# Input projections of a hybrid decoder layer: plain fp32 products in place of split fp32r ones, taken tile by tile

## The chip, the core and the metric

The kernel runs on one core of a Trainium2 chip. Times are microseconds on the device for the whole program. The comparison is between medians of several executions; profiles are of one execution each. TensorE is the matrix engine (its weight loads are listed apart), VectorE (DVE), ScalarE (ACT), GpSimd (POOL) and SyncE (SP, which here only issues transfers) are the others.

## What is computed

One decoder layer for 512 tokens of width 1024, all in fp32:

```python
xn = rms_norm(h, ln1[l])
proj = xn @ w_in[l]          # 1024 x 2840
c_h, c_b, c_c, q, kc, vc, ksl, vsl, kwn, vwn, g = jnp.split(proj, SPLIT_POINTS, axis=-1)
conv_out = c_b * short_conv(c_c * c_h, conv_w[l])
kc_c = compress_blocks(r(kc), cmp_pos_k[l], cmp_k_w1[l], cmp_k_w2[l])   # gelu(blocks @ w1) @ w2
vc_c = compress_blocks(r(vc), cmp_pos_v[l], cmp_v_w1[l], cmp_v_w2[l])
gates = jax.nn.sigmoid(g)
attn_out = nsa(q, kc_c, vc_c, ksl, vsl, kwn, vwn, gates)
mix = jnp.concatenate([rms_norm(conv_out, gn_conv[l]), rms_norm(attn_out, gn_attn[l])], axis=-1)
h = h + mix @ w_out[l]
h = h + peer(rms_norm(h, ln2[l]), ...)   # 8 heads x top 16 of 16384 experts, rows gathered from memory
```

and a final RMS norm. The compression layer has 62 blocks (two groups of 31), 2048 inputs and 256 hidden units.

## The kernel before

The 512 tokens are four tiles of 128. The program has two parts. The first computes the input projections for all four tiles, the convolution, the compression of keys and values, and then attention, output product, expert queries and the first top-k lists of tile 0 alone. The second part goes through 4 x 128 gathers of expert rows (8 KB for each of 128 partitions, line 805, issued by GpSimd), four to a group; for each, VectorE forms dot products (L1707) against the token rows that TensorE spread into PSUM (L1321), and TensorE adds up the values (L1304). Work of the next tile is laid between the gathers. Its order is written out by hand in plans (`first_plan`, `second_plan`, `later_plan`, `conv_plan`): lists of steps per engine and gap, which each engine runs in order. `AHEAD` is the part ahead of the first gather; in it the pieces of the convolution alternate with attention steps of tile 0. Every engine runs its own program strictly in order, and semaphores tie them.

Weights come in pieces of 128 x 1024 fp32 (512 KB), in the order of `STREAM1`, into the `stream` buffer of four slots; SyncE issues all such transfers in one queue. A piece of `channels` is a 1024 x 128 block of weights.

Start: the four tiles of x are squared and summed by ScalarE (L826), multiplied by ln1 on VectorE (L1392), all four scale factors are computed at once by a Newton chain (`rstd`), the tiles are scaled, transposed by TensorE (L1047, eight 128x128 transposes a tile), and split: `xn_hi` is an fp32r copy made by ScalarE (L844), `xn_lo` the difference made by VectorE (L1411). Each weight piece is split in the same way by `split_hi` (L835) and `split_lo` (L1404) into one of three buffer pairs. TensorE waits for the low parts of all of x, and then adds three fp32r products for each product (high x high, high x low, low x high):

```python
parts = ((0, 0), (0, 1), (1, 0))
for c in range(DC):
    for a, b in parts:
        ins = nc.tensor.matmul(banks[:, use % 2, :], w[a][:, c, :], xn[b][:, c, :], ...)
```

in `channels` (L1058: kc, vc, ks, kw, q0 to q3, then twelve pieces h, c, b of the convolution, 512 token columns each), `tokens` (L1069: v for tile after tile, tokens as the stationary side, 256 columns) and for the gates (L1092: 24 weight columns stationary, 512 token columns). The gates then go through an exponential on ScalarE (L866), four transposes (L1039) and VectorE. `hidden` (L1107) is the first compression layer, plain fp32, with the 62 blocks as stationary side and 256 weight columns moving; its result is transposed by L1131. The output product (L1253, yc and ya) and the expert queries (L1273) are plain fp32 products in both kernels.

## Time and profile before

| | |
|---|---|
| three executions | 1646.33, 1651.02, 1650.82 us; median 1650.82 |
| profiled execution | 1649.21 us, span from first to last instruction 1647.5 us |
| busy, share of the span | TensorE 75%, its weight loads 40%, VectorE 71%, ScalarE 23%, GpSimd 30% |
| instructions | TensorE 6076, VectorE 3216, ScalarE 1109, GpSimd 539 |
| transfers | 593.48 MB, 360 GB/s over the span; 536.90 MB of them gathers |
| mean granted TensorE clock | 0.831 of full speed |

Records of matrix products overlap: a record's duration contains the latency through the array, so the cost of one in a stream is the distance between starts. A weight load has a record of its own. Busy shares are averages over parts with different limits, so the rows below are cut by stretch.

### The profile page before, as it was taken

The numbers are of one execution on the slowest core, as the hardware profiler recorded it, in microseconds if no ns is written. First come the engines' busy times: TensorE is split into PE (matmuls) and PEld (weight loads), VectorE is DVE, ScalarE is ACT, GpSimd is POOL, SyncE is SP. The second block draws the span as 40 slices with busy tenths as digits, with TensorE's granted clock in tenths as the row PEclk, the third lists the DMA queues.
The fourth block names the chain that finished last, engine by engine and source line by source line (L and its number), as shares of the span: only waits on it lengthen the run. The fifth ranks groups of instructions, "written<-read, shape, count | busy, mean of one in ns | idle before, by whom it ended". The sixth has DMA issues, their size and how long they took to land.

```text
span 1647.5 us, 18894 instructions
## 1 busy us (share of the span) xinstructions
PE 1234.1 (75%) x6076; PEld 655.9 (40%) x6076; DVE 1170.2 (71%) x3216; ACT 372.1 (23%) x1109; POOL 493.1 (30%) x539
## 2 busy tenths in 40 slices
PE   6999858867876767888866768788777677766764
PEld 5878643443342334533332345343233233322221
DVE  5335587888777788687777786887777788865555
ACT  4213221133211122223111212222111211111110
POOL 1000013333332323224332322334333333333331
PEclk9999979888897778878887778987888677877677
DMA  6342279999999999989999989889999999999995
GB/s 246 94 142 101 109 258 401 382 385 393 405 424 422 424 378 367 380 327 406 423 424 423 423 332 366 351 365 410 424 423 423 401 395 424 423 423 423 423 423 241
DMA packets 89296, 593.48 MB, mean 360 GB/s; under 512 B 10480, under 2 KB 11120, under 8 KB 23280
## 3 DMA queue, kind: packets, MB, share of 16 engines
q0 software_dynamic: 73728, 536.90, 79.2%
q1 hardware_dynamic: 15472, 55.38, 9.4%
q8 instruction: 50, 0.82, 0.2%
q14 instruction: 46, 0.38, 0.1%
HBM read 589.10 MB, written 2.10 MB: 359 GB/s over the span
## 4 chain that ended last, share of the span: by engine, by line
PE 36%; DMA 28%; DVE 22%; issue 10%; POOL 3%; ACT 2%; SPq 0%; POOLq 0%; DVEq 0%; ACTq 0%
DMA ring<-uv_dram,idxq 23%; PE acc L1304 8%; PE wide L1273 6%; DVE ring L1707 5%; DMA w_out_sb<-uv_dram,idxq 5%; PE acc L1058 4%; PE turn L1321 4%; PE att_ps L1321 4%; PE wide L1058 3%; POOL ring L805 2%; PE wide L1172 2%; PE wide L1253 1%; DVE w_out_sb L1707 1%; DVE atmp L1571 1%; DVE atmp L1573 1%
## 5 line engine op out<-in xcount | busy, mean ns | idle before, releaser
L805 POOL DMA_INDIRECT ring<-uv_dram,idxq x416 | 394.4, 948 | 759.6 <-PE acc L1304 616.5
L1321 PE MATMUL turn<-xcat,sel 128*128 128x512 f32 x512 | 223.8, 524 | 250.5 <-DVE ph L1707 223.9
L1304 PE MATMUL acc<-ring 128*32 128x512 f32 x1664 | 334.9, 780 | 15.7 <-DVE ring L1725 15.5
L1707 DVE CUSTOM_DVE_ANT_0 ring<-ring,att_ps 128x1024 f32<-128x1024 f32 x208 | 253.4, 1218 | 119.8 <-DMA ring<-uv_dram,idxq 95.8
L1321 PE MATMUL att_ps<-xcat,sel 128*128 128x512 f32 x512 | 231.3, 540 | 101.5 <-DVE ph L1707 101.0
L1707 DVE CUSTOM_DVE_ANT_0 ring<-ring,turn 128x1024 f32<-128x1024 f32 x208 | 253.1, 1217 | 67.6 <-DMA ring<-uv_dram,idxq 54.2
L1321 PEld LDWEIGHTS turn<-xcat,sel 128*128 128x128 f32 x512 | 93.0, 226 | 432.2 <-DVE ph L1707 374.7
L994 ACT ACTIVATE sel<-block_cols,one_row 128x128 fp32r<-128x128 f32 x512 | 193.4, 394 | 268.8 <-PE turn L1321 204.1
L1321 PEld LDWEIGHTS att_ps<-xcat,sel 128*128 128x128 f32 x512 | 98.0, 235 | 195.5 <-DVE ph L1707 164.9
L805 POOL DMA_INDIRECT w_out_sb<-uv_dram,idxq x96 | 90.1, 938 | 194.0 <-PE acc L1304 169.4
L1304 PE MATMUL acc<-w_out_sb,ring 128*32 128x512 f32 x384 | 129.8, 813 | 1.7 <-DVE ring L1725 1.6
L1304 PEld LDWEIGHTS acc<-ring 128*32 128x32 f32 x1664 | 63.3, 132 | 158.3 <-issue 106.6
L1273 PEld LDWEIGHTS wide<-convT,stream 128*128 128x128 f32 x768 | 101.4, 206 | 4.7
L1273 PE MATMUL wide<-convT,stream 128*128 128x128 f32 x768 | 101.3, 289 | 0.0
L1725 DVE SCALAR_TENSOR_TENSOR ring<-pt,pg 128x16 f32<-128x16 f32 x128 | 24.1, 188 | 89.1 <-issue 55.0
L1707 DVE CUSTOM_DVE_ANT_0 w_out_sb<-w_out_sb,att_ps 128x1024 f32<-128x1024 f32 x48 | 58.5, 1218 | 28.1 <-DMA w_out_sb<-uv_dram,idxq 23.3
L1009 ACT ACTIVATE pt<-pt 128x4 f32<-128x4 f32 x128 | 25.7, 201 | 225.9 <-DVE pt L1717 225.9
L1707 DVE CUSTOM_DVE_ANT_0 w_out_sb<-w_out_sb,turn 128x1024 f32<-128x1024 f32 x48 | 58.4, 1217 | 15.0 <-DMA w_out_sb<-uv_dram,idxq 11.1
L918 ACT ACTIVATE probs<-wide,nmax 128x128 f32<-128x128 f32 (+3 forms) x64 | 33.7, 527 | 121.0 <-DVE nmax L1526 118.5
L1404 DVE TENSOR_TENSOR w_lo<-stream,w_hi 128x1024 fp32r<-128x1024 f32 x22 | 26.8, 1221 | 45.3 <-ACT w_hi L835 45.2
L1172 PEld LDWEIGHTS wide<-vtok,probsT 128*128 128x128 f32 x288 | 47.5, 241 | 16.0 <-ACT probsT L929 9.7
L1172 PE MATMUL wide<-vtok,probsT 128*128 128x64 f32 x288 | 49.0, 324 | 4.5 <-ACT convT L819 3.4
(243 smaller groups left out, 1564.1 us busy)
## 6 DMA issues: line engine op xcount, KB each, us to landing
stream<-wq_dram SPq DMA_DIRECT2D x52, 512.0 KB, 8.7
stream<-wpack_dram SPq DMA_DIRECT2D x30, 512.0 KB, 4.3
ring<-uv_dram,idxq POOLq DMA_INDIRECT x416, 12.9
w_out_sb<-w_out_dram SPq DMA_DIRECT2D x2, 2048.0 KB, 7.6
xh<-x_dram SPq DMA_DIRECT2D x4, 512.0 KB, 6.5
out_dram<-xn SPq DMA_DIRECT2D x4, 512.0 KB, 9.4
w_out_sb<-uv_dram,idxq POOLq DMA_INDIRECT x96, 12.6
subk<-subk_dram SPq DMA_DIRECT2D x1, 1024.0 KB, 9.0
```

The costliest lines, as they stand in the source:

```text
L805: nc.gpsimd.indirect_dma_start(out=slot(n, slice(0, 2 * D)), out_offset=None, in_=A["uv"], in_offset=bass.IndirectOffsetOnAxis(ap=idxq[:, ...
L918: nc.scalar.activation(probs[:, n % 2, 0:keys], wide[:, use % 2, 0:keys], ACT.Exp, bias=nmax[:, n:n + 1], accum_out=sums[:, b, h:h + 1]).t ...
L994: nc.scalar.activation(sel[:, n % SELS, :], block_cols[:, :, :].rearrange("p b k -> p (b k)"), ACT.Copy, scale=one_row[:, j % 2, i:i + 1]) ...
L1009: nc.scalar.activation(z, z, ACT.Tanh, scale=GELU_C).then_inc(tanh_ready, 1)
L1058: ins = nc.tensor.matmul(banks[:, use % 2, :], w[a][:, c, :], xn[b][:, c, :], start=(c == 0 and (a, b) == parts[0]), stop=(c == DC - 1 and ...
L1172: ins = nc.tensor.matmul(to, probsT[:, n % 2, kb * P:(kb + 1) * P], vtok[:, kb, b, (h // HPG) * HD:(h // HPG + 1) * HD], start=(kb == 0), ...
L1273: ins = nc.tensor.matmul(wide[:, use % 2, a * P:(a + 1) * P], w[:, c, :], xT2s[t > 0][:, c * P:(c + 1) * P], start=(c == 0 and p == 0), st ...
L1304: ins = nc.tensor.matmul(acc[32 * j:32 * j + 32, half, :], zbuf[:, at:at + 32], slot(n, slice(D + half * 512, D + (half + 1) * 512)), star ...
L1321: ins = nc.tensor.matmul(xb[n % 2][:, half, :], sel[:, n % SELS, :], xcat[:, j // 2, half * 512:(half + 1) * 512], start=True, stop=True)
L1404: v.tensor_tensor(w_parts[m % NSP][1][:], stream[:, n % SLOTS, :], w_parts[m % NSP][0][:], ALU.subtract).then_inc(w_lo, 1)
L1707: v.tensor_tensor_reduce(u, u, xb[n % 2][:, :, :].rearrange("p a d -> p (a d)"), 1.0, 0.0, ALU.mult, ALU.add, ph[:, group % 2, j:j + 1]).t ...
L1725: v.scalar_tensor_tensor(slots[:, group % ZG, :, :, 7], bcast(z, BLK), 1.0, pg[:], ALU.add, ALU.mult).then_inc(z_ready, 1)
```

## The change

- `channels`, `tokens` and the gates use one plain fp32 product where there were three fp32r ones. The splits of x, of the weight pieces and of wg are gone, with their steps in the plans.
- x is scaled tile by tile: tile 0's factor is computed as soon as its sum is there, those of tiles 1 to 3 together; scale and ln1 go in one VectorE instruction. `turn_x(t)` transposes a tile into two of four PSUM banks, ScalarE copies it to `xn`. The program of TensorE is turn_x(0), turn_x(1), tokens(0), turn_x(2), tokens(1), turn_x(3), tokens(2), tokens(3).
- v comes first, and the gates with it: for each chunk of a tile, the 128x128 block of tokens is stationary for a product with 24 columns of wg and one with 256 columns of v. The gates come out with tokens on partitions, and their transposes go.
- `hidden` has the weights stationary (two products of 62 columns for each chunk), so that its transposes go too; 0.5 of the gelu moves to its copy out of PSUM.
- The stream has eight slots in the first part, the order of pieces starts with v0, v1, and the compression weights come before the convolution's. wg is loaded ahead of the pieces, and the second half of w_out is loaded during the convolution and not after it, as `xn_lo` no longer lies there.

```diff
-STREAM1 = (["kc", "vc", "ks", "kw", "q0", "q1", "q2", "q3", "v0", "v1"]
-           + ["h0", "c0", "b0"] + [f"w1k{i}" for i in range(4)] + [f"w1v{i}" for i in range(4)]
-           + [f"{s}{c}" for c in range(1, CC) for s in "hcb"])
+STREAM1 = (["v0", "v1", "kc", "vc", "ks", "kw", "q0", "q1", "q2", "q3"]
+           + [f"w1k{i}" for i in range(4)] + [f"w1v{i}" for i in range(4)]
+           + [f"{s}{c}" for c in range(CC) for s in "hcb"])
...
+                if n >= SLOTS:
+                    sp.wait_ge(stream_used, n - SLOTS + 1)
+                sp.dma_start(pieces[n % SLOTS], src).then_inc(streamed[n % SLOTS], 16)
+
+            sp.dma_start(wg, A["wg"]).then_inc(wg_in, 16)
...
-            for n in range(SLOTS, 9):
+            for n in range(SLOTS, SLOTS + 3):
                 piece(n, A["wpack"][n])
...
+                if n in (N1 - 4, N1 - 2):
+                    half = int(n == N1 - 2)
+                    sp.dma_start(w_out[:, CC * half:CC * half + CC, :],
+                                 A["w_out"][:, CC * half:CC * half + CC, :]).then_inc(w_out_in[half], 16)
...
-                nc.scalar.activation(w_parts[m % NSP][0][:], stream[:, n % SLOTS, :], ACT.Copy).then_inc(w_hi, 1)
...
+                    nc.scalar.activation(xn[:, 4 * i:4 * i + 4, t * P:(t + 1) * P],
+                                         x_banks[(2 * t + i) % 4].rearrange("p (c q) -> p c q", c=4),
+                                         ACT.Copy).then_inc(xn_ready, 1)
...
+            def turn_x(t):
+
+                pe.wait_ge(xw_ready, t + 1)
+                if t >= 2:
+                    pe.wait_ge(xn_ready, 2 * (t - 1))
...
                 for c in range(DC):
-                    for a, b in parts:
-                        ins = nc.tensor.matmul(banks[:, use % 2, :], w[a][:, c, :], xn[b][:, c, :],
-                                               start=(c == 0 and (a, b) == parts[0]),
-                                               stop=(c == DC - 1 and (a, b) == parts[-1]))
-                        let_go(ins)
+                    ins = nc.tensor.matmul(banks[:, use % 2, :], w[:, c, :], xn[:, c, :], start=(c == 0),
+                                           stop=(c == DC - 1))
+                    let_go(ins)
...
+            def tokens(t):
...
+                    lhs = xn[:, c, t * P:(t + 1) * P]
+                    last = nc.tensor.matmul(gates, lhs, wg[:, c * GATES:(c + 1) * GATES], start=(c == 0),
+                                            stop=(c == DC - 1))
+                    ins = nc.tensor.matmul(out, lhs, v_parts[c // CC][:, c % CC, :], start=(c == 0),
+                                           stop=(c == DC - 1))
...
+            turn_x(0)
+            turn_x(1)
+            pe.wait_ge(wg_in, 16)
+            for t in range(TILES):
+                tokens(t)
+                if t + 2 < TILES:
+                    turn_x(t + 2)
...
-                    ins = nc.tensor.matmul(wide[0:NBLK, use % 2, 0:256], kvb[:, a, m, :], w[:, m % 4, :],
-                                           start=(m == 0), stop=(m == LPAIRS - 1))
-                    let_go(ins)
+                    for hh in range(2):
+                        ins = nc.tensor.matmul(wide[:, use % 2, hh * NBLK:(hh + 1) * NBLK],
+                                               w[:, m % 4, hh * P:(hh + 1) * P], kvb[:, a, m, :],
+                                               start=(m == 0 and hh == 0), stop=(m == LPAIRS - 1),
+                                               skip_group_check=True)
+                        let_go(ins)
...
-            dve.wait_ge(x_squared, TILES)
-            rstd(rstd_x[:], mean_x[:], rstd_ready)
...
+            for first, last in ((0, 1), (1, TILES)):
+                dve.wait_ge(x_squared, last)
+                rstd(rstd_x[:, first:last], mean_x[:, first:last])
+                for t in range(first, last):
+                    dve.wait_ge(x_in[t], 16)
+                    v.scalar_tensor_tensor(xw[t], xh[:, t, :], rstd_x[:, t:t + 1], ln1, ALU.mult,
+                                           ALU.mult).then_inc(xw_ready, 1)
```

## Rows read from the trace of the kernel before

**Rows 1.** Busy time by stretch of the span, as its header names the columns.

```profile
core 0: us, PE busy (x) PEld busy (x) DVE busy (x) ACT busy (x) POOL busy (x), PEclk, DMA share, GB/s
0.00:22.70 22.70, 6.47 (x32) 6.26 (x32) 15.53 (x30) 14.55 (x22) 4.12 (x23) 1.00 0.87 338
22.70:84.40 61.70, 61.69 (x313) 49.92 (x314) 18.87 (x22) 16.72 (x23) 0.00 (x0) 1.00 0.38 111
84.40:180.00 95.60, 95.54 (x468) 73.76 (x467) 42.23 (x95) 28.20 (x76) 3.18 (x3) 1.00 0.30 100
180.00:230.60 50.60, 39.98 (x258) 29.98 (x256) 36.51 (x126) 9.90 (x22) 1.29 (x2) 0.98 0.58 187
230.60:590.00 359.40, 263.27 (x1316) 133.07 (x1316) 280.85 (x809) 81.31 (x269) 126.97 (x134) 0.83 0.98 402
...
943.00:1293.00 350.00, 262.64 (x1355) 135.71 (x1354) 266.51 (x746) 83.06 (x259) 115.98 (x123) 0.84 0.95 389
```

**Rows 2.** The chain that ended last, in order of time: start us, us, what.

```profile
22.71 44.77 PE wide L1058 x192
67.48 11.38 PE wide L1069 x96
78.86 5.54 PE wide L1092 x24
84.40 7.05 PE wide L1107 x32
```

**Rows 3.** The same chain cut out from 98 to 240 us.

```profile
167.43 5.69 PE acc L1058 x24
...
230.58 1.12 POOL ring L805
```

**Rows 4.** Waits of TensorE from 22 to 240 us: total us, times, longest.

```profile
PE wide L1058 <- DVE xn_lo L1411: 1.6, 1, 1.6
```

**Rows 5.** Timeline, TensorE: first product of q3's piece, first of v.

```profile
61.72 0.40 PE L1058 MATMUL wide<-xn_hi,w_hi 128*128 128x512 f32 x1
...
67.32 0.28 PE L1069 MATMUL wide<-w_hi,xn_hi 128*128 128x256 f32 x1
```

**Rows 6.** Timeline, weight loads of the plain fp32 output product, third to past the last.

```profile
192.02 0.19 PEld L1253 LDWEIGHTS wide<-w_out_sb,probsT 128*128 128x128 f32 x1 [0.24 <-issue]
...
198.03 0.14 PEld L1039 LDWEIGHTS turn<-ident,xn 128*128 128x128 f32 x1 [0.24 <-issue]
```

**Rows 7.** Groups of instructions, 0 to 340 us: xcount, busy us, mean ns, idle before.

```profile
L1404 DVE TENSOR_TENSOR w_lo<-stream,w_hi 128x1024 fp32r<-128x1024 f32 x22 | 26.8, 1221 | 45.3 <-ACT w_hi L835 45.2
...
L1253 PEld LDWEIGHTS wide<-w_out_sb,convT 128*128 128x128 f32 x64 | 12.6, 201 | 13.8 <-issue 13.3
```

**Rows 8.** Timeline, weight loads: eight plain fp32 records with 64 columns each.

```profile
116.59 0.97 PEld L1146 LDWEIGHTS wide<-ring 128*128 128x128 f32 x8
```

**Rows 9.** Timeline, all engines, the start.

```profile
6.42 1.22 DVE L1392 TENSOR_TENSOR ring<-xh,convT 128x1024 f32<-128x1024 f32 x1 [0.35 <-DMA convT<-ln_dram]
...
11.30 0.19 ACT L826 ACTIVATION_READ_ACCUMULATOR probs<-xh 128x1 f32 x1
...
11.59 0.17 DVE L1366 TENSOR_SCALAR newton<-mean_x 128x4 f32<-128x4 f32 x1
...
13.77 1.42 DVE L1398 TENSOR_SCALAR ring<-ring,rstd_x 128x1024 f32<-128x1024 f32 x2
14.64 1.57 PEld L1047 LDWEIGHTS turn<-ident,ring 128*128 128x128 f32 x8 [14.64 <-issue]
...
15.87 0.57 ACT L844 ACTIVATE xn_hi<-turn 128x512 fp32r<-128x512 f32 x1
```

**Rows 10.** One line's instructions: duration ns, min/median/max, first and last start.

```profile
L1744 DVE SCALAR_TENSOR_TENSOR xn<-xh,stat,lnf x4: 1284/1284/1285, 605.2 to 1643.1; 128x1024 f32<-128x1024 f32 x4
```

**Rows 11.** Timeline, 170 to 240 us: the late weights, four transposes.

```profile
179.98 0.33 SPq L742 DMA_DIRECT2D w_out_sb<-w_out_dram  x1
...
200.12 0.42 PEld L1039 LDWEIGHTS turn<-ident,xn 128*128 128x128 f32 x4 [1.30 <-DVE xn L1666]
```

More of the change, by code:

```diff
@@ L361, in conv_plan @@
 def conv_plan(plan):
-    for k in range(4, 3 * CC):
-        plan[k - 1]["act"].insert(0, ("split", CONV0 + k))
-        plan[k - 1]["dve"].append(("split", CONV0 + k))
     for c in range(1, CC):
@@ L482, in layer @@
         acc = ctx.enter_context(nc.psum_tensor("acc", [P, 2, 512], F32))
-        x_banks = [z[:, i, :] for z in (turn, att_ps, acc, wide) for i in range(2)]
+        x_banks = [z[:, i, :] for z in (att_ps, acc) for i in range(2)]
         xb = (turn, att_ps)
@@ L1065, in tokens @@
-            def tokens(out, t, w):
-                for c in range(DC):
-                    for a, b in parts:
-                        ins = nc.tensor.matmul(out, xn[b][:, c, t * P:(t + 1) * P], w[c][a],
-                                               start=(c == 0 and (a, b) == parts[0]),
-                                               stop=(c == DC - 1 and (a, b) == parts[-1]))
-                        let_go(ins)
-                return ins
+                    ins = nc.tensor.matmul(banks[:, use % 2, :], w[:, c, :], xn[:, c, :], start=(c == 0),
+                                           stop=(c == DC - 1))
@@ new lines, in channels @@
+                    let_go(ins)
+                ins.then_inc(full[use % 2], 1)
+                held[0] = stream_used
+            def tokens(t):
+                use = WIDE["va" if t < 2 else "vb"]
+                pe.wait_ge(xn_ready, 2 * t + 2)
+                out = wide[:, use % 2, t % 2 * 256:t % 2 * 256 + 256]
+                gates = turn[:, TURN["gt"] % 2, t * GATES:(t + 1) * GATES]
+                for c in range(DC):
+                    if t == 0 and c % CC == 0:
+                        v_parts.append(piece(STREAM1.index(f"v{c // CC}")).rearrange("p (c n) -> p c n", c=CC))
+                    lhs = xn[:, c, t * P:(t + 1) * P]
[3 more added lines that the diff above has]
+                                           stop=(c == DC - 1))
+                    if t == TILES - 1 and c == CC:
+                        ins.then_inc(stream_used, 1)
+                if t == TILES - 1:
+                    last.then_inc(turn_full[TURN["gt"] % 2], 1)
+                if t % 2:
+                    ins.then_inc(wide_full[use % 2], 1)
@@ L1079, in _ @@
-            w = [[z[:, c % CC, :] for z in halves[c // CC]] for c in range(DC)]
-            for name, first in (("va", 0), ("vb", 2)):
-                use = WIDE[name]
-                wait_free(pe, wide_free, use)
-                for k in range(2):
-                    ins = tokens(wide[:, use % 2, k * 256:(k + 1) * 256], first + k, w)
-                ins.then_inc(wide_full[use % 2], 1)
-            held[0], held[1] = w_parts_used, 2
-            pe.wait_ge(wg_lo, 1)
-            use = WIDE["gt"]
@@ L1089, in _ @@
-            wait_free(pe, wide_free, use)
-            for c in range(DC):
-                for a, b in parts:
-                    ins = nc.tensor.matmul(wide[0:GATES, use % 2, :], wg_parts[a][:, c, :], xn[b][:, c, :],
-                                           start=(c == 0 and (a, b) == parts[0]),
-                                           stop=(c == DC - 1 and (a, b) == parts[-1]))
-                    let_go(ins)
-            ins.then_inc(wide_full[use % 2], 1)
             def hidden(a):
@@ L1113, in _ @@
             hidden(0)
-            wait_read(pe, wide_free, WIDE["gt"])
-            transposes("gt", [sigT[:, t * P:(t + 1) * P] for t in range(TILES)], GATES)
             hidden(1)
@@ L1123, in _ @@
                 conv(k)
+            conv(2)
             pe.wait_ge(hid_out, 2)
-            use = TURN["hid"]
-            wait_free(pe, turn_free, use)
-            for a in range(2):
-                for hh in range(2):
-                    o = (2 * a + hh) * NBLK
-                    ins = nc.tensor.transpose(turn[:, use % 2, o:o + NBLK], hx[0:NBLK, a, hh * P:(hh + 1) * P],
-                                              ident[0:NBLK, 0:NBLK])
-            ins.then_inc(turn_full[use % 2], 1)
-            conv(2)
-            wait_read(pe, turn_free, use)
             use = WIDE["kcc"]
@@ L1435, in _ @@
             then(v.memset(zc[:, :, 0:2], 0.0))
-            for m in range(8, CONV0 + NSP):
-                split_lo(m)
-            use = TURN["gt"]
-            wait_full(dve, turn_full, use)
-            sg = sig[:, :, :, :].rearrange("p t a h -> p (t a h)")
-            v.tensor_scalar(sg, turn[:, use % 2, 0:TILES * GATES], 1.0, None, ALU.add).then_inc(turn_free[use % 2], 1)
-            wait_read(dve, turn_free, use)
-            then(v.reciprocal(sg, sg))
             def hidden(a):
```

175 lines of the change are left out of this document (44 added, 131 removed).

## The prediction, made before the changed kernel was seen to run

> **What bounds the kernel now.** I read the table of stretches first [rows 1]. The reader is to see four stretches of 350 to 359 us, one for each tile of tokens, in which the DMA engines are busy 95 to 98% of the time (two of the four are shown, the slowest and the fastest), and ahead of them 230.6 us with a different limit. From 22.7 to 180 us TensorE is busy 61.69 of 61.70 and 95.54 of 95.60 us, while VectorE has 18.9 and 42.2 and ScalarE 16.7 and 28.2. So the projections are bound by TensorE, and the splitting on ScalarE and VectorE runs beside it: 22 subtractions of 1.22 us, idle 45 us before them waiting for ScalarE's copies [rows 7], and TensorE waits for such a part once, 1.6 us, at the first product [rows 4].
>
> The chain of waits says the same: it lies on TensorE from 22.71 us without a piece of another engine [rows 2], each conv piece included (5.69 us for its 24 products), until the attention of tile 0, the output product and the first top-k lists bring the first gather at 230.58 [rows 3]. What TensorE needs longer before 180 us comes off or on that moment microsecond for microsecond. The change touches nothing behind it.
>
> **The change, part by part.**
>
> *Channel projections: 20 pieces (kc, vc, ks, kw, q0 to q3, 12 of the convolution).* Before, a piece is 8 chunks of three fp32r products with 512 columns: 24 records start from 61.72 to 67.32, 5.60 us, 0.233 us each [rows 5]. After, it is 8 plain fp32 products of the same size. The kernel already has that product in L1253: 4 per half of a row block, 8 halves of yc make 32 products, and the group has 64 records [rows 7]; one product is two records. Their loads follow each other from 192.02 to 198.03, 14 steps of 0.429 us [rows 6]. A piece is then 16 x 0.429 = 6.87 us, +1.27, and 20 pieces are **+25.4 us**. All of it is on the path: TensorE has no idle time to take it from. The nearest rows with other sizes bound the record at 0.22 us per 256 columns (7.05 us for 32 in L1107, rows 2), 0.44 for 512, so +1.44 a piece, +29; below, I have no row under 0.429.
>
> Here a page of the Trainium skill is weighed. The row shows 0.429 us a record and two records a product, against 3 x 0.233. By the Trainium skill, "FP8 and Floating Point Precision", section "TensorE Precision Notes", true fp32 takes four passes through the array, high and low part of each side. A sum by that rule alone, four passes at the spacing of the split products, would be 160 x (4 x 0.233 - 3 x 0.233) = +37 us for this part; what the row gives is less.
>
> *v and gates.* Before, 96 products with 256 columns take 11.38 us and 24 of the gates 5.54 [rows 2], 16.92 together. After, each of 32 (tile, chunk) pairs has a plain product with 256 columns (two records of 0.22, 14.1 us in all) and one with 24 columns and the same 128x128 stationary side: 64 records. The nearest row for a short record behind a full weight load is L1146: the loads of eight records with 64 columns take 0.97 us, so (0.97 - 0.19)/7 = 0.111 us a record, which the load sets and not the columns [rows 8]. I take 64 x 0.111 = 7.1, so 21.2 us, **+4.3**. Bounds: loads wholly hidden behind the 256-column records, 14.1 us (-2.8); a short record as dear as a long one, 28.2 us (+11.3).
>
> *Compression layers.* Before, 32 records with 62 columns of weights and 256 moving take 7.05 us, and the second layer repeats it [rows 2]. After, weights are stationary, 32 products of 62 columns, 64 records a layer: 64 x 0.111 = 7.1 us [rows 8]. **0**. Bounds: columns alone, a quarter of 0.22 us, 3.5 us a layer (-7 for both); 0.119 a record, that of the split v products, which also have a full load each (11.38/96, rows 2), 7.6 us (+1.1 for both). I keep 0, since the row has the same load and nearly the same columns.
>
> *The transposes of the gates and of the hidden layer* go: 8 short ones at 0.42/4 = 0.105 us [rows 11], **-0.8**.
>
> *Start, tile by tile.* ln1 and x0 are in at 6.42 [rows 9]. A Newton chain lasts 13.77 - 11.59 = 2.2 us for four columns [rows 9]; I use it for one column too. Then one scalar-tensor-tensor with 1024 columns, 1.28 us [rows 10]: xw0 at 9.9. Eight transposes take 1.57 us [rows 9]. ScalarE has its four squares behind it at 11.49 [rows 9], as before, then two copies of 0.57: tile 0 is ready at 12.7. But TensorE's program has the transposes of tile 1 ahead of tile 0's products, and these wait: ScalarE's last sum 11.49, Newton 13.8, xw1 15.1, transposes 16.7. All products of tile 0, and everything behind them, stand behind this wait. Tile 0 starts at 16.7 and not at 22.71; the transposes of tiles 2 and 3 then lie on the path, 2 x 0.9 us. At the start the eight transposes run at 0.2 us each, twice the 0.105 of rows 11, though the granted clock reads 1.00 there [rows 1]; I add 1.5 us for the first products at such a pace. So 16.7 + 1.8 + 1.5 - 22.7 = **-2.7**. Bounds: no slow products, -4.2; all of tile 0's 5.3 us at half pace, +1.1.
>
> *At nothing.* The copies and subtractions of 22 pieces, of x and of wg leave ScalarE and VectorE; they ran beside TensorE [rows 4, 7]. Without TensorE as cover they would have been worth 22 x 1.22 us. SyncE now issues wg ahead of the pieces, eight pieces at once and kv2's transfers behind three more; v0 and v1 are the next MB after x and have until 16.7 us, kvb is wanted only when q3 is over, some 35 us after vc. The second half of w_out moves from 179.98 [rows 11] to some 60 us earlier, and the first wq pieces move up a little; the product that wants w_out, ya, runs from 191.5 us (its third load is at 192.02, [rows 6]). If the pieces came late, TensorE would wait at a piece's first load.
>
> **Sum.** 25.4 + 4.3 + 0 - 0.8 - 2.7 = **+26.2 us**. The profiled execution has a span of 1647.5 us and took 1649.2; the median of the runs is 1650.8, 1.6 higher. The span becomes 1673.7, the execution 1675.4, the median **1677**. This is 1.6% slower.
>
> **The rivals.**
>
> *Short records cost more* (the gates' at 0.22 us, compression's at 0.119). Then +7.0 and +1.1 on the sum: 1685. For it: in L1107 a weight load of only 62 columns did not make records shorter than their columns. Against: rows 8. Chance 8%.
>
> *Short records hide.* The gates' loads slip behind the long records: -7, and up to -7 in compression: 1663 to 1670. Against: rows 8 shows a load setting the pace. Chance 7%.
>
> *Plain products run at four of the split products' steps.* That is 0.466 us a record in place of 0.429, 320 x 0.037 = +12: 1689. It would be so if L1253 is quick for where its operands lie. Against: L1253 has the same shapes. By the Trainium skill, "FP8 and Floating Point Precision", section "TensorE Precision Notes", this would be the result. Chance 6%.
>
> *The granted clock gives way* in 160 us of unbroken plain fp32: it reads 1.00 for 180 us and 0.83 from 230 us on [rows 1]. At 0.83, 160 us become 193: 1710. Against: where it is low TensorE is idle a quarter of the time; in the projections never. Chance 3%.
>
> *The other side: the gathers give it back.* The tiles' stretches are 359.4 to 350.0 us long with the same transfers [rows 1]. If the later start changed how gathers and TensorE mesh, and all four ran like the shortest, 1417 us become 1400: 1660. To fall within 0.3% (5 us) more than 21 us must come back, 5.3 in each tile; from there this decides. Against: DMA engines are 95% busy even in the shortest, so 5% is all there is, and it is not caused by the start. Chance 4%, of which 1% faster.
>
> *The forecast*, 72%: 1665 to 1685, its terms' bounds with the start's.
>
> **How the numbers follow.** A measurement of this kernel tells about 0.3% from no change, 5 us. Forecast, dear short records, hidden ones, four steps and low clock are all slower: 96%. Same 3%, faster 1%. The range reaches from 1663 (hidden short records) to 1691 (four steps, and 2 us of scatter among runs), which leaves out the low clock and the giving back, with tails 10 to 15%.
>
> **What the new profile would show.** A channel piece in 16 records at 0.43 us steps, 6.9 us; granted clock 1.00 until the first gather; tile 0's products from about 17 us with gates' and v's records in pairs, 5.3 us a tile; compression about 7 us a layer; no TensorE waits between 17 us and the end of the convolution; VectorE's and ScalarE's busy time down by some 30 and 27 us; the first gather at about 257 us; four stretches of 350 to 360 us after it. Wrong would make it: a record step other than 0.43, a wait for a piece, or gathers that do not keep their pace.

## The result, and the profile of the changed kernel

Before: 1648.95 us, median of 4 runs (1646.33 to 1651.02). After: 1675.85 us, median of 4 runs (1673.87 to 1680.14). The ratio is 1.0168, with a 95% interval of [1.0143, 1.0192]: the change makes the kernel 1.7% slower. 1677 was forecast, with a range of 1663 to 1691. The forecast was counted from 1650.8, the median of three of these four runs of before, so its difference was +26.2 us; the measured one is +26.9. The profiled execution of the changed kernel took 1673.87 us, with a span of 1672.1.

Read it in the order of [rows 1 to 3]. First the busy times of the page of after: engine, busy us, share of the span, instructions.

```profile
PE 1266.4 (76%) x5980; PEld 640.9 (38%) x5980; DVE 1137.3 (68%) x3189; ACT 348.1 (21%) x1084; POOL 493.0 (29%) x539
```

VectorE does 32.9 us less than before (1170.2) and ScalarE 24.0 less (372.1). The splits are gone from them, and the kernel is slower all the same. The stretches show where; this is busy time by stretch of after, cut where its stages end.

```profile
core 0: us, PE busy (x) PEld busy (x) DVE busy (x) ACT busy (x) POOL busy (x), PEclk, DMA share, GB/s
0.00:43.50 43.50, 30.33 (x161) 27.43 (x162) 9.23 (x27) 10.71 (x18) 4.12 (x23) 1.00 0.56 217
43.50:112.70 69.20, 69.20 (x258) 38.59 (x257) 6.02 (x15) 5.82 (x11) 0.00 (x0) 1.00 0.43 133
112.70:208.70 96.00, 95.95 (x299) 47.02 (x298) 28.34 (x78) 18.67 (x65) 3.14 (x3) 1.00 0.28 100
208.70:259.30 50.60, 40.00 (x258) 30.00 (x256) 36.51 (x126) 9.92 (x22) 1.27 (x1) 0.97 0.33 104
259.30:610.00 350.70, 265.08 (x1306) 133.18 (x1306) 272.29 (x791) 76.17 (x259) 123.86 (x131) 0.82 0.97 398
...
960.00:1310.00 350.00, 261.81 (x1362) 137.18 (x1365) 268.89 (x750) 82.91 (x256) 117.28 (x124) 0.84 0.95 391
```

The stretch behind the convolution is 50.60 us long, as it was in [rows 1], with the same work in it. The tiles' stretches are as full of transfers as before. All of the loss lies ahead of 208.7 us, where TensorE stays busy (69.20 of 69.20 us, 95.95 of 96.00) and VectorE and ScalarE have still less to do than they had. The chain of waits of after puts it on the clock: start us, us, what.

```profile
43.50 54.93 PE wide L1007 x128
98.43 14.24 PE wide L1059 x128
112.67 20.66 PE acc L1007 x48
...
201.60 7.06 PE acc L1007 x16
...
259.30 1.12 POOL ring L782
```

Eight channel pieces take 54.93 us (6.87 each), where eight took 44.77 in [rows 2]. The conv piece shown takes 7.06 us where the one of [rows 3] took 5.69; over the whole convolution the difference is 1.25 us a piece. The first gather starts at 259.30 and not at 230.58: +28.7 us. TensorE has no wait at all in the list of waits from 16 to 208 us. From the first gather to the end of the span are 1412.8 us against 1416.9.

The weight loads of the channel products, from the timeline of after, answer to [rows 6].

```profile
44.20 0.19 PEld L1007 LDWEIGHTS wide<-ring,stream 128*128 128x128 f32 x1 [0.24 <-issue]
...
51.92 0.19 PEld L1007 LDWEIGHTS wide<-ring,stream 128*128 128x128 f32 x1 [0.24 <-issue]
```

18 steps in 7.72 us: 0.429 us, the step of the output product in [rows 6]. The start answers to [rows 9]: VectorE's scaling and the loads of the transposes of tiles 0 and 1.

```profile
8.51 1.29 DVE L1338 SCALAR_TENSOR_TENSOR ring<-xh,rstd_x,convT 128x1024 f32<-128x1024 f32 x1
...
9.91 1.57 PEld L998 LDWEIGHTS att_ps<-ident,ring 128*128 128x128 f32 x8 [9.91 <-issue]
...
13.77 2.48 DVE L1338 SCALAR_TENSOR_TENSOR ring<-xh,rstd_x,convT 128x1024 f32<-128x1024 f32 x2
...
15.11 1.57 PEld L998 LDWEIGHTS acc<-ident,ring 128*128 128x128 f32 x8 [3.63 <-DVE ring L1338]
```

Tile 0 is turned at 11.5, and its products stand behind the wait for tile 1, as forecast. These begin at 16.87 (16.7 forecast). But look at their spacing, in TensorE's timeline of after:

```profile
15.11 1.97 PE L998 MATMUL acc<-ident,ring 128*128 128x128 f32 x8 [3.23 <-DVE ring L1338]
16.87 0.46 PE L1024 MATMUL turn<-ring 128*128 128x24 f32 x2
17.16 1.20 PE L1026 MATMUL wide<-stream,ring 128*128 128x256 f32 x2
18.15 0.46 PE L1024 MATMUL turn<-ring 128*128 128x24 f32 x2
...
24.55 0.30 PE L1024 MATMUL turn<-ring 128*128 128x24 f32 x2
24.70 0.68 PE L1026 MATMUL wide<-stream,ring 128*128 128x256 f32 x2
25.21 0.30 PE L1024 MATMUL turn<-ring 128*128 128x24 f32 x2
```

A chunk is 1.28 us at first (16.87 to 18.15, six chunks), and 0.655 us from 24.55 on. That is 1.95 times, about the ratio of the engine's two clock levels (1.2 and 2.4 GHz), although the granted clock reads 1.00 in this stretch. Tile 0 takes 9.0 us in place of 5.3, and the first channel product starts at 43.50 where the forecast's terms lead to 41.2.

### The profile page after: what moved, and what is told of

Its sections match the earlier page's. It is cut to its first block, busy times and chain, and to the rows that moved or that the text cites. A ratio compares the mean times of both kernels' runs of the same rounds, so it can differ in the third digit from the quotient of the medians.

```text
span 1672.1 us, 18632 instructions
## 1 busy us (share of the span) xinstructions
PE 1266.4 (76%) x5980; PEld 640.9 (38%) x5980; DVE 1137.3 (68%) x3189; ACT 348.1 (21%) x1084; POOL 493.0 (29%) x539
## 4 chain that ended last, share of the span: by engine, by line
PE 37%; DMA 26%; DVE 22%; issue 10%; POOL 3%; ACT 2%; SPq 0%; POOLq 0%; DVEq 0%; ACTq 0%
DMA ring<-uv_dram,idxq 21%; PE acc L1247 7%; DVE ring L1609 5%; PE wide L1216 5%; PE acc L1007 5%; DMA w_out_sb<-uv_dram,idxq 5%; PE turn L1264 4%; PE att_ps L1264 3%; PE wide L1007 3%; POOL ring L782 2%; PE wide L1196 2%; PE wide L1115 2%; DVE w_out_sb L1609 1%; PE wide L988 1%; PE wide L1026 1%
## 5 line engine op out<-in xcount | busy, mean ns | idle before, releaser
L1247 PE MATMUL acc<-ring 128*32 128x512 f32 x1664 | 330.9, 776 | 15.8 <-DVE ring L1627 15.8
L1247 PE MATMUL acc<-w_out_sb,ring 128*32 128x512 f32 x384 | 125.9, 791 | 2.3 <-DVE ring L1627 2.3
L1115 PEld LDWEIGHTS wide<-vtok,probsT 128*128 128x128 f32 x288 | 47.4, 243 | 16.4 <-ACT probsT L887 10.9
L1101 PE MATMUL wide<-kT,qT 64*128 64x128 f32 (+3 forms) x128 | 49.5, 548 | 0.0
```

Source lines behind the costliest of these rows:

```text
L1101: nc.tensor.matmul(wide[:, use % 2, 0:(t + 1) * P], qT[rows, j, t * P:(t + 1) * P], kT[rows, b, 0:(t + 1) * P], start=True, stop=True).the ...
L1115: ins = nc.tensor.matmul(to, probsT[:, n % 2, kb * P:(kb + 1) * P], vtok[:, kb, b, (h // HPG) * HD:(h // HPG + 1) * HD], start=(kb == 0), ...
L1247: ins = nc.tensor.matmul(acc[32 * j:32 * j + 32, half, :], zbuf[:, at:at + 32], slot(n, slice(D + half * 512, D + (half + 1) * 512)), star ...
```

## The experiments

Ahead of them, two questions. Are the plain products the loss, and all of it (and not, say, transfers that come late because the splits no longer pace them)? And what makes the first products of tile 0 slow: that TensorE had too little to do ahead of them, or that the first chunks of the run are slow wherever they stand? Later runs ask where the good part of the change is. Each measured time is a median, and each ratio is taken against runs of the kernel before made beside it on the same chip (their medians are 1648.1 to 1648.4). Moments inside a kernel are from its one profile.

**The plain channel products alone, in the kernel before.**

```diff
-                    for a, b in parts:
-                        ins = nc.tensor.matmul(banks[:, use % 2, :], w[a][:, c, :], xn[b][:, c, :], ...)
+                    ins = nc.tensor.matmul(banks[:, use % 2, :], w[0][:, c, :].bitcast(F32),
+                                           xn[0][:, c, :].bitcast(F32), start=(c == 0), stop=(c == DC - 1))
```

> The kernel before with one edit: each chunk of the 20 channel pieces is one plain fp32 product of the high parts, where there were three fp32r products (so the low parts of these projections are left out of the result); the splits, the order and all waits stay. The theory (TensorE sets the end of the first part, a plain product is two records of 0.429 us against three of 0.233) expects +1.27 us a piece, a piece of 6.87 us, the first gather at 256.0 us in place of 230.6, and about +25 us in the median. The rival that a plain product takes four of the old steps expects 7.5 us a piece and +37 us. The rival that the splits on ScalarE and VectorE set the pace expects no change.

Measured: 1676.07 us, ratio 1.0175 [1.0140, 1.0210]. The chain of waits of this kernel:

```profile
21.98 55.20 PE wide L1057 x128
...
255.98 1.12 POOL ring L805
```

The splits still run, on ScalarE and VectorE, and the loss is there in full: first gather +25.4 us, and twenty times 1.27 is 25.4. That it agrees to the tenth is chance: in this profile the products start 0.7 us earlier than in before (21.98 and 22.71), since the transposes ahead of them left the slow pace sooner, and so the products cost some 26.1. So the splits cost nothing where they stood, and the product's form is the loss. This also separates it from everything else in the change: queue order, start, and slots are those of before.

**Filled start: TensorE kept busy ahead of tile 0.**

```diff
+            fill(12)          # products of the identity with itself, result unused
             turn_x(0)
+            fill(16)
             turn_x(1)
```

> The changed kernel with 12 plain fp32 products of the identity matrix (128 columns) ahead of the transposes of tile 0, and 16 more between those of tile 0 and tile 1, all into a PSUM bank that is overwritten later. In the changed kernel the first 5.8 us of the real products run at twice their later spacing. Theory A, that TensorE's own work in the microseconds before sets the pace: the products of tile 0 start at full pace, 5.24 us and not 9.0 for that tile, the transposes of tile 1 take 0.9 us and not 1.6, and the first channel product starts at about 39.0 us and not 43.5. Theory B, that the slow pace lasts to a fixed time of the program (about 24 us): nothing moves, 43.5.

Measured: 1671.76 us, ratio 1.0140 [1.0098, 1.0183]. TensorE's timeline of this kernel:

```profile
15.15 1.09 PE L998 MATMUL acc<-ident,ring 128*128 128x128 f32 x8 [0.61 <-DVE ring L1345]
16.08 0.30 PE L1024 MATMUL turn<-ring 128*128 128x24 f32 x2
...
16.73 0.30 PE L1024 MATMUL turn<-ring 128*128 128x24 f32 x2
```

(In after the slow chunks last 7.7 us, and not 5.8 as the expectation has it.) The spacing is 0.65 us from the first chunk on, the transposes take 1.09 us and not 1.97, and channels start at 38.95 (39.0 expected). Its runs (1665.66 to 1674.43) overlap those of after a little. So the slow chunks come from what TensorE did before them, not from their place in the program or from late data. By the Trainium skill, "TensorE: Matmul & The Clock Gate", section "Why this matters for your kernels", one has to run matmuls ahead of those that are to be measured, or they run at the lower clock; by that rule, the spacing agrees, with 1.28 us a chunk in after and 0.65 here, though the granted clock reads 1.00 in both.

But of the 4.55 us won at the channels only 2.9 are left at the first gather (256.41). The rest goes at the query product behind the output stage. Busy time by stretch around it in this kernel:

```profile
226.00:231.40 5.40, 5.29 (x32) 5.10 (x32) 2.21 (x8) 0.07 (x1) 0.00 (x0) 0.68 0.27 66
```

That product in this kernel's timeline:

```profile
225.85 5.44 PE L1223 MATMUL wide<-probs,stream 128*128 128x128 f32 x32 [0.89 <-ACT probs L910]
```

The same product in the timeline of after:

```profile
230.39 3.81 PE L1216 MATMUL wide<-probs,stream 128*128 128x128 f32 x32 [0.89 <-ACT probs L910]
```

The same 32 records behind the same idle 0.89 us take 5.44 us at a granted clock of 0.68 and 3.81 us, at 1.00, in after. The 5.95 us ahead of it don't differ; busy time by stretch in this kernel:

```profile
219.85:225.80 5.95, 4.04 (x15) 1.87 (x13) 3.79 (x9) 1.20 (x2) 0.00 (x0) 1.00 0.00 1
```

And in after:

```profile
224.39:230.34 5.95, 4.04 (x15) 1.87 (x13) 3.78 (x9) 1.20 (x2) 0.00 (x0) 1.00 0.00 1
```

**Tile 0's products ahead of tile 1's transposes.**

```diff
             turn_x(0)
-            turn_x(1)
...
                 tokens(t)
-                if t + 2 < TILES:
-                    turn_x(t + 2)
+                for n in ((1, 2), (3,), (), ())[t]:
+                    turn_x(n)
```

> The changed kernel with the products of tile 0 ahead of the transposes of tile 1, so that they don't stand behind tile 1's scaling (order: transposes 0, products 0, transposes 1 and 2, products 1, transposes 3, products 2 and 3). They can start at 12.7 us and not 16.9. [...] Theory B (slow until about 24 us in any case) expects 42.2.

Measured: 1678.71 us, ratio 1.0193 [1.0157, 1.0228]; its runs (1675.98 to 1680.71) overlap those of after, so no gain is shown. TensorE's timeline:

```profile
12.86 0.59 PE L1024 MATMUL turn<-ring 128*128 128x24 f32 x2 [0.76 <-ACT ring L809]
...
19.40 0.41 PE L1024 MATMUL turn<-ring 128*128 128x24 f32 x2
19.65 0.68 PE L1026 MATMUL wide<-stream,ring 128*128 128x256 f32 x2
```

The products start 4.0 us earlier and are slow for five chunks, 12.86 to 19.4. Channels start at 40.12. With a slow pace up to about 24 us in any case it would be 42.2, and with 2 us lost to the slow pace 38.7; neither is met, and 3.1 us are lost (five chunks of 1.28 and not 0.655 us). The slow pace ends at 19.4 here and at 24.55 in after, so not at a fixed time of the run. The query product takes 5.4 us here too, so the first gather is at 257.56, only 1.7 us earlier than after's.

**v first and tile by tile, products left split.** The kernel before, with the change's order: pieces v0 and v1 at the front, `tokens` before `channels`.

```diff
+            for t in range(3):
+                turn_x(t)
+            halves = [split_piece(name, CC) for name in ("v0", "v1")]
...
+                pe.wait_ge(xn_lo, 2 * t + 2)
+                ins = tokens(wide[:, use % 2, k * 256:(k + 1) * 256], t, w)
...
             for name in ("kc", "vc", "ks", "kw", "q0", "q1", "q2", "q3"):
                 channels(name, wide, wide_full, wide_free, WIDE[name])
```

> The kernel before, still with split fp32r products, with only the order of the change: v first, tile by tile, while the later tiles are being split, the gates after the channel pieces. The theory (what the change gained is the start, and it doesn't need the plain products) expects v's products from about 19 us, the first channel product at 30.5 to 31.5 us, where before it would be 22.7 + 11.4 = 34.1 behind v, so some 3 us less: the first gather at about 227.5, the median 1645 to 1647. A rival: ScalarE and VectorE, which still split x and the pieces, hold v back so far that nothing is gained.

Measured: 1647.31 us, ratio 0.9994 [0.9975, 1.0013]. The chain of waits:

```profile
23.19 8.59 PE wide L1072 x72
31.78 44.50 PE wide L1061 x192
...
230.21 1.12 POOL ring L805
```

The convolution starts 2.0 us earlier than before (96.99 against 98.95), the query product is 1.6 us longer (5.4), and 0.4 us is left of 3 expected. With split products too, then, v tile by tile brings the convolution forward by 2 us only, and the time of the whole can't be told from before's.

**The gates' columns in v's product.** The changed kernel, with wg beside v in memory and one product with 280 columns in place of two with 24 and 256.

```diff
-                    last = nc.tensor.matmul(gates, lhs, wg[:, c * GATES:(c + 1) * GATES], ...)
                     ins = nc.tensor.matmul(out, lhs, v_parts[c // CC][:, c % CC, :], ...)
...
-                out = wide[:, use % 2, t % 2 * 256:t % 2 * 256 + 256]
+                out = wide[:, use % 2, 0:VG]           # VG = 256 + GATES
```

> The changed kernel with the 24 gate columns behind v's 256 in one product of 280 columns for each tile and chunk (the weights are laid out so in memory), where it had two products with the same stationary side. Theory: the 64 short records cost what their weight loads cost, 0.111 us each, twice that for the 16 of tile 0 that run at the slow pace; 24 more columns cost 0.02 us a record. So 7.1 + 1.8 - 1.6 = 7.3 us less: the first channel product at about 36.2 us in place of 43.5, the first gather at 252.0 (or 253.6, if the query product behind the attention of tile 0 takes 5.4 us in place of 3.8, as in two of the experiments on the changed kernel), the median near 1669. The rival that short records hide behind the long ones expects a loss of 1.6 us, 45.1.

Measured: 1665.05 us, ratio 1.0104 [1.0080, 1.0129]: 10.8 us less than after. TensorE's timeline of this kernel:

```profile
15.10 1.97 PE L1003 MATMUL acc<-ident,ring 128*128 128x128 f32 x8 [3.26 <-DVE ring L1338]
16.86 4.43 PE L1030 MATMUL wide<-w_out_sb,ring 128*128 128x280 f32 x16
...
22.01 3.94 PE L1030 MATMUL wide<-w_out_sb,ring 128*128 128x280 f32 x16
```

A chunk is now two records of 0.236 us (22.17 to 25.94, 3.77 us for 16, in the chain of waits), 0.472 and not 0.655: the 64 short records cost 32 x 0.183 = 5.9 us. The channels start 9.1 us earlier than in after (34.37; 36.2 was expected). The other 3.3 us come from a thing that I had not expected: tile 0 starts at the same moment, behind the same transposes at the slow pace, and runs at nearly full pace at once (4.2 us for 16 records), where the pairs of short and long records stayed slow for 7.7 us.

The form of the records need not be the reason. The slow pace ends at different moments from profile to profile where the work is the same. The third batch of transposes in TensorE's timeline of before:

```profile
18.11 1.91 PE L1047 MATMUL acc<-ident,ring 128*128 128x128 f32 x8
```

And in that of the first run, which has the same program up to there:

```profile
17.98 1.04 PE L1047 MATMUL acc<-ident,ring 128*128 128x128 f32 x8
```

From the start of the first batch (14.67 and 14.79) to the end of this one are 5.35 us in the one and 4.23 in the other. One profile of each form does not tell whether form or chance ended the slow pace of this kernel sooner.

**Both good parts together: split products, merged gates, the change's compression.** The v pieces and the gates have parts of their own; otherwise the kernel of the fourth run with the 280-column product and `hidden` as in the change.

```diff
-                    ins = nc.tensor.matmul(wide[0:NBLK, use % 2, 0:256], kvb[:, a, m, :], w[:, m % 4, :], ...)
+                    for hh in range(2):
+                        ins = nc.tensor.matmul(wide[:, use % 2, hh * NBLK:(hh + 1) * NBLK],
+                                               w[:, m % 4, hh * P:(hh + 1) * P], kvb[:, a, m, :], ...)
```

> Experiment 4 (split fp32r products, v tile by tile) with the gates as 24 more columns of v's split products and the compression layers with stationary weights as in the change. The gates' own 24 products with 512 columns (5.54 us) and their transposes (0.4) go, 96 records get 0.01 us longer (+1.0), the transposes of the hidden layer go (0.4), compression itself stays at 7.1 us a layer. In sum 5.3 us less than experiment 4: the first gather at 224.9 us if the query product behind the attention of tile 0 takes 5.4 us as there, 223.3 if 3.8; before it was 230.6. The median should be 1641 to 1643, 0.3 to 0.45% faster than before. A rival: ScalarE, which now evacuates two parts for each tile beside the splits, delays v and takes the gain.

Measured: 1649.85 us, ratio 1.0012 [0.9997, 1.0026]; the gain is missing, and the first gather is at 233.19 in place of 223.3. Busy time by stretch of this kernel, around its compression layers:

```profile
77.00:82.50 5.50, 5.49 (x49) 5.33 (x47) 2.10 (x3) 1.58 (x2) 0.00 (x0) 1.00 0.29 92
82.50:84.40 1.90, 0.91 (x5) 0.92 (x5) 0.00 (x0) 0.00 (x0) 0.00 (x0) 0.74 1.02 408
84.40:100.80 16.40, 16.40 (x78) 16.40 (x79) 1.09 (x4) 0.31 (x1) 0.00 (x0) 0.50 0.61 186
```

TensorE's waits in this kernel, the row of this stage (total us, times, longest):

```profile
PE wide L1112 <- DMA stream<-wpack_dram: 1.0, 1, 1.0
```

The gates' 5.54 us used to stand between the channels and the compression. With them (the fourth run, the same order of the stream) the only wait for these pieces is 0.5 us, in the second layer. Without them the fourth piece of compression weights comes 1.0 us late: its slot is freed only by the split of the conv piece b0. Behind that wait the granted clock is 0.50, the lower level, for 16.4 us in which TensorE has no gap (16.40 busy of 16.40), at 0.21 us a record in place of 0.11. The two layers take 23.6 us in place of 14.2: with a wait of 1.0 us, 9.4 us are lost.

**Filled query product.** The sixth kernel, with 4 and 3 products of the identity around the transposes ahead of the query product.

```diff
                     transposes(("x2", t, i), [xn2[:, (4 * i + c) * P:(4 * i + c + 1) * P] for c in range(4)])
+                    for _ in range(0 if t else 4 - i):
+                        nc.tensor.matmul(acc[:, 1, 0:P], ident[:], ident[:], start=True, stop=True)
```

> Experiment 6 with four and three plain fp32 products of the identity matrix (128 columns, into a PSUM bank that nobody reads by then) behind the two pairs of transposes ahead of the first query product of tile 0, where TensorE otherwise idles about 1 us each. Theory A, that idle time ahead decides whether the clock falls in the query product: it takes 3.8 us here whatever it does in experiment 6, and the first gather comes 1.6 us earlier if it took 5.4 there. Theory B, that it falls by the moment alone: the query product is as in experiment 6. The median moves by 1.6 us at most, which the runs can't tell; the trace can.

Measured: 1649.03 us, ratio 1.0006 [0.9985, 1.0026]. Inconclusive: the query product takes 3.8 us in the kernel without the filling too, so there was nothing to take away. The compression again ran at the lower level (16.85 us for 80 records).

**The compression weights ahead of b0.** The sixth kernel, with b0 behind the compression weights in the stream, and b0's split moved behind them on ScalarE and VectorE.

```diff
-           + ["h0", "c0", "b0"] + [f"w1k{i}" for i in range(4)] + [f"w1v{i}" for i in range(4)]
+           + ["h0", "c0"] + [f"w1k{i}" for i in range(4)] + [f"w1v{i}" for i in range(4)] + ["b0"]
```

> Experiment 6 with the compression weights ahead of b0 in the stream, so that the fourth of them no longer waits for the slot of b0, which is freed only when b0 is split (b0's split moves behind the first two steps of the hidden layers). In experiment 6 TensorE waited 1.0 us for that piece, the granted clock fell to 0.5 behind the wait, and the compression layers took 23.6 us in place of 14.2. Theory: without the wait the clock stays at 1.00 as in the changed kernel, compression takes 14.2 us, the convolution starts at about 91.5 us (98.9 before), the first gather comes at 223.1 us (224.8 if the query product runs slow), and the median is 1640 to 1643. The rival that the weights-stationary form itself brings the clock down in this place expects 0.5 again and no gain over experiment 6.

Measured: 1638.00 us, ratio 0.9953 [0.9935, 0.9972]: faster than both kernels, 10.1 us under before. Busy time by stretch of this kernel around the compression:

```profile
78.00:83.70 5.70, 5.70 (x53) 5.68 (x51) 0.00 (x0) 0.60 (x1) 0.00 (x0) 1.00 0.46 137
83.70:92.90 9.20, 8.94 (x80) 8.81 (x79) 1.09 (x4) 0.31 (x1) 0.00 (x0) 1.00 0.81 273
```

And the convolution's start in its chain of waits:

```profile
92.88 16.71 PE acc L1070 x72
```

The wait is 0.3 us, the granted clock stays 1.00, and the two layers take 14.9 us (78.02 to 92.88; the convolution was expected at 91.5). The first gather is at 223.78 (223.1 expected), 6.8 us ahead of before's. The median gained some 3 us more than that; 6.8 lies inside the interval of the ratio, which is 4.6 to 10.7 us.

**The old compression form, wait kept.** The sixth kernel, with `hidden` as it was before the change (32 records with 256 columns a layer, and the transposes of the result).

```diff
-                    for hh in range(2):
-                        ins = nc.tensor.matmul(wide[:, use % 2, hh * NBLK:(hh + 1) * NBLK], ...)
+                    ins = nc.tensor.matmul(wide[0:NBLK, use % 2, 0:256], kvb[:, a, m, :], w[:, m % 4, :], ...)
```

> Experiment 6 with its wait, but with the compression layers in the form of the kernel before (62 columns of blocks stationary, 256 weight columns moving, results transposed). The wait for the fourth piece stays, about 1 us. Theory A, that the wait alone brings the clock down: the records double to 0.44 us and compression takes over 20 us. Theory B, that the wait does so only with short records behind it, in which most of the time goes to weight loads: the clock stays at 1.00, compression with its wait and transposes takes 15.6 us, the convolution starts at about 93 us, the first gather comes at 225 us.

Measured: 1643.11 us, ratio 0.9965 [0.9946, 0.9985]. The same row of TensorE's waits in this kernel:

```profile
PE wide L1110 <- DMA stream<-wpack_dram: 1.7, 1, 1.7
```

Its busy time by stretch:

```profile
77.00:84.40 7.40, 5.71 (x26) 3.16 (x24) 2.10 (x3) 1.65 (x2) 0.00 (x0) 1.00 0.47 153
84.40:93.40 9.00, 8.96 (x41) 5.26 (x41) 1.54 (x4) 0.42 (x1) 0.00 (x0) 1.00 0.84 298
```

The wait is longer, 1.7 us, and the granted clock is still 1.00 behind it; the convolution starts at 93.44 (93 expected) and not at 100.82; the first gather is at 226.74 (225 expected, and the query product takes 5.4 us here). So a wait of this length did not bring the clock down by itself in this profile, nor did the 0.5 us of the fourth run, which has the old form too. The fall was seen only with the wait and the other form together: 62 columns for each load of 128, the loads busy 5.33 of 5.49 us of work ahead of the wait, where here it is 3.16 of 5.71. That is one profile with a wait over 1 us and the old form, and two (the sixth and the seventh run) with the new one. The medians fit it, 1649.85 and 1649.03 in those two against 1643.11 here; but at the query product the clock fell or not with the same 5.95 us of work ahead, so it is likely, and not shown, that the form decides. By the Trainium skill, "TensorE: Matmul & The Clock Gate", section "HAM oscillation — how this bites in real kernels", waits for transfers between bursts of products put the products behind them on the lower clock, and an order of the loop without them keeps the engine at the upper one; the waits that it tells of are longer than the ones here. By that rule, the sixth and the eighth run agree, 0.50 against 1.00, already with a wait of 1.0 us, and this one does not, 1.00 behind 1.7 us.

**Both: the early weights and the old form.** The diffs of the last two together.

> The order of experiment 8 with the compression form of the kernel before. No wait and long records: compression 14.6 us, the convolution from 91.9 us, the first gather at 223.9 us (225.5 if the query product runs slow), within 1 us of experiment 8, the median 1641 to 1644, 0.3 to 0.45% faster than before.

Measured: 1640.13 us, ratio 0.9951 [0.9935, 0.9968]; its first gather is at 223.92 (223.9 expected). With no wait ahead of it the compression costs nearly the same in both forms (14.47 us here, 14.24 in after), so the change's form neither wins nor loses by itself.

## Why the prediction held, and where it missed

*Channels, +25.4: right.* In the trace of after 8 pieces are 10.2 us longer (54.93 against 44.77) and the convolution, from its first product to its end, 15.0 us (96.0 against 81.0): 25.2. The first run isolates it, at 25.4 in the first gather and 26.1 from its earlier start. The step of 0.429 us, taken from the output product of the same kernel, held. That split products pay three records for a product and plain ones two is no help where a record of the one takes 0.233 us and of the other 0.429. The rival of four steps a product is refuted, since 2 x 0.429 is 3.7 steps of 0.233, and so is the sum of 37 us that put each of the four passes of the Trainium skill ("FP8 and Floating Point Precision", section "TensorE Precision Notes") at one such step.

*v and gates, +4.3: right.* At full pace a chunk takes 0.655 us, so 32 take 21.0 us; 21.2 was forecast. With 0.22 us for each of the two long records, as forecast, 0.108 is left for each of the short ones: the price of a short record behind a full weight load, 0.111, read from eight records in another stage [rows 8], held, and the rivals of dear and of hidden short records fall. The fifth run confirms it from the other side, 5.9 us for 32 pairs.

*Compression, 0: right here, with a condition that the prediction did not see.* 14.24 us for both layers, 14.1 before (7.05 each). The sixth run shows the condition: with a wait of 1.0 us in it the same form takes 9.4 us more.

*Transposes, −0.8: −0.5 in the sum.* From the first compression product to the convolution it is 14.24 us where it was 14.55 (84.40 [rows 2] to 98.95 in the same chain): 0.3 less, for those of the gates. The convolution's stretch is 15.0 us longer, 0.2 less than 12 x 1.27. Of it the first three pieces, among which the transposes of the hidden layer stood, are 3.2 us longer (20.66 against 17.47), 0.6 less than 3 x 1.27, and the other nine are 11.8 us longer, 0.4 more than theirs; where that 0.4 comes from is not shown.

*Start, −2.7: this step failed in the profiled execution, by its size.* The order and the moments were right: tile 0's products wait for tile 1's transposes and begin at 16.87 (16.7). The slow pace was mis-sized. It was put at 1.5 us, and it was six chunks of 1.28 − 0.655 us, 3.8. The start is worth −0.2 us and not −2.7, and that is the whole difference between +26.2 and +28.7 at the end of the convolution: 25.2 + 4.0 − 0.3 − 0.2. The bound, all of tile 0 at half pace, was the nearer value: the trace of before shows eight transposes at twice their time at this place [rows 9], and the chunks behind them in the new order followed just as little work. It shows more of this, too: 24 transposes in a row at that pace, 5.35 us. The second run shows the cause: with TensorE filled ahead, the 3.8 us are gone. What the start costs in other executions stays open: behind the same work as in after, the slow pace cost 0.5 us in the profile of the fifth run and 3.8 in that of after, with 1.5 forecast between them.

*VectorE and ScalarE, some 30 and 27 us less: 32.9 and 24.0,* and worth nothing, as the first run shows, in which they keep their work.

*The granted clock and the transfers: right up to the end of the convolution.* The clock is 1.00 so far, and 0.97 from there to the first gather, where the forecast said 1.00 (before has 0.98 [rows 1]), and there is no TensorE wait from 16 to 208 us. The forecast +26.2 in the first gather (257) came out at +28.7 (259.3).

*The gathers.* In the profiled executions 4.1 us come back behind the first gather (1412.8 against 1416.9). It is no mechanism: in the ten other profiled kernels this part is 1411.0 to 1419.5 us long and does not follow the time of the first gather. Kernels with their first gather at 223.8 and 223.9 (the eighth and the tenth run) have 1411.0 and 1419.5. A later start is passed on to the end, as forecast, with a scatter of some 4 us on it. The medians' difference, +26.9, lies between the +28.7 of the first gather and the +24.7 of the profiled executions.

The forecast of 1677 thus owes a little to luck: the missed 2.5 us at the start and the gathers' scatter have opposite signs, and the median of before that it was counted from was 1.9 us above that of the four runs.

*What stays open.* Why the query product takes 3.8 us in some kernels (before, after, and the first, fifth to eighth and tenth run) and 5.4 in others (the second, third, fourth and ninth), is not settled. The instructions are the same, and so is the stretch ahead of it: in the 5.95 us before it TensorE is busy 4.04 or 4.05 us in ten of the twelve profiles, and the four with 5.4 us are among them. The one run that aimed at it had nothing to remove. Nor is it known whether one kernel shows both from one execution to the next. It is worth 1.6 us. What the chip looks at when it lowers the clock behind a short wait for one form of records and not for the other is not shown either; the runs show only that the two together did it twice, and that neither did it alone (the old form with a wait of 1.7 us or 0.5 us, the new form with 0.3 us of wait or none). Why the slow pace at the start lasts as long as it does is open as well.

## What to carry to other kernels

Price a product by its record's step in the same kernel's trace, not by its count of records: three split records at 0.233 us beat two plain ones at 0.429, and work taken off engines that run beside the bound is worth nothing. Where stationary loads set the pace, give the short product's columns to the long one (5.9 us for 24 columns here). And when you remove work ahead of a stage that is fed by a stream, look at which transfer it covered, as nine us were lost here with a wait of 1 us.

## What the runs showed of the hardware

- A granted clock of 1.00 in the profile's row does not exclude the slow pace at the start: from 16.87 to 24.55 us the spacing is 1.95 times the later one at a granted clock of 1.00. Read the spacing of equal records there.
- How long the slow pace at the start lasts differs from profile to profile: 24 transposes took 5.35 us in one and 4.23 in another with the same program; and from the same start, 280-column records were at nearly full pace from the first tile on (16 in 4.2 us), and pairs of 24- and 256-column ones were slow for 7.7 us. Work ahead takes it away: with 28 products of the identity there was no slow record in tile 0.
- The clock can fall or not behind what looks like the same work: 32 records of the query product took 5.4 us in four profiles (granted clock 0.68 in that of the second run) and 3.8 in eight, with TensorE busy 4.04 or 4.05 of the 5.95 us ahead in all of the four and six of the eight.
- The lower clock can last through work without a gap: 0.50 for 16.4 us behind a wait of 1.0 us, with records of 62 columns at 0.21 us; behind a wait of 1.7 us it stayed at 1.00 with records of 256 columns, in one profile.
- The split products' record of 512 columns takes 0.233 us and the plain one's 0.429, 1.84 times.
